# A hybrid encoder layer rewritten: tokens on partitions, and two instruction streams woven into each other

## The chip, the cores and the metric

One Trainium2 chip, all eight NeuronCores, one program on each; core b works on batch element b, and nothing is exchanged between the cores. The metric is the device time of one execution in microseconds, that of the slowest core. Engines are named as in the profile: PE (TensorE, matmul), DVE (VectorE), ACT (ScalarE), POOL (GpSimd), SP (the engine that issues most DMAs).

## The reference

One encoder layer and a final norm on x of 8 x 4096 tokens x 1024 channels, in float32:

```
n = rms_norm(h, norm_mix);  proj = n @ w_in              # 5376 columns, split into ten parts
o = gla(q, k_f, log f_f, v) + reversed gla(q, k_b, log f_b, v)   # 4 heads, 128 x 128 state, chunks of 64
o = rms_norm_per_head(o) * hg_norm * silu(g_r);  y_rec = o @ w_br_rec
y_att = window_gqa_sink(rotary(q_a), rotary(k_a), v_a) @ w_br_att   # 8 heads, 2 kv heads, |i-j| <= 128
h += (sigmoid(gate_r) * y_rec + sigmoid(gate_a) * y_att) @ w_out
n = rms_norm(h, norm_mem);  h += softmax((n @ w_q) K^T / 16) V @ w_o     # K, V from 256 memory rows, 4 heads
n = rms_norm(h, norm_ffn);  u, g = split(n @ w_up)       # 2 x 2816 columns
h += (silu(conv3(g) + conv_b) * u) @ w_down;  out = rms_norm(h, final_norm)
```

The recurrence per token t is S_t = diag(f_t) S_{t-1} + k_t v_t^T and o_t = S_t^T q_t with k = 1 - f and f = lb + (1 - lb) sigmoid(z); both sides of it, forward and backward in time, are summed.

## The kernel before

It works on tiles of 512 tokens, in two passes over the eight tiles of a core. Activations lie with channels on the partitions and tokens along the free dimension (hT, nT: 128 x 8 x 512). The matrix operands are bf16, the sums and the residual float32.

The first pass goes backward over the tiles: it loads x and transposes it by 32 float matmuls (load_x_tile, L560), norms it (rmsnorm: squares L573, a matmul with ones, logarithm L579 and exponential), projects (proj_F, the matmul of L589, 512 columns each), makes keys and values of the window attention and runs the backward recurrence (hgrn_tile). n, silu(q), v and the backward output go to DRAM. Between the passes K and V of the memory are made. The second pass goes forward: x is loaded and transposed again, then come the forward recurrence, the window attention (scores L914, exponential L918), the gates with the two branch projections, the output projection, a norm, the memory attention, a norm, the up-projection with the convolution (taps L1042 to L1044, activation L1025, product L1026), the down-projection, the final norm and a transposition back to token rows. A carry of one column joins neighbouring tiles (L1059).

In hgrn_tile the decays of a tile are scanned (L642), k is transposed (L685), and then eight chunks follow one another: scores, mask, state increment, output, and the update of the state U by L728, four heads each.

Everything stands in one program order; each operation is issued on its engine in that order, and Sched puts a wait before it wherever a buffer's last writer or readers run elsewhere. While a chain of small steps runs, the next dense stage has not been issued yet: no tile's work is interleaved with another's. Eight PSUM banks go round.

Weights lie in DRAM as float32 (wall, 128 rows). At the start POOL copies them to bf16 (wscr) by 42 DMAs that cast, DRAM to DRAM, all through Sched.dma (L96); from there SP streams them through a ring of four slots of 128 x 4096 (ring_next), in both passes, as a fixed list (weight_plan) has them. The casts share four buffers, one per weight group, as their write targets, so that a cast waits for the one before it in its group:

```
bgrp = bufs("wgrp", 4)
...
for g, g_end in enumerate(wbounds):
    ...
        S.dma("pool", wscr_d[:, a:b], wall_d[:, a:b], writes=[bgrp[g]])
```

## Time and profile before

| | |
|---|---|
| time, median of 2 runs | 4493.18 us (4358.73 and 4627.64) |
| span of the profiled execution, slowest core | 4340.4 us |
| PE / DVE / ACT / POOL busy | 72% / 47% / 32% / 1% |
| instructions in the span | 51205 |
| DMA packets of the core | 93070, 470.85 MB |

The span runs from the first to the last instruction of the slowest core; the time also holds what lies around it. Busy shares are those of the span. The profiled execution stands beside the lower of the two times. "PEclk" and "clock" are the share of TensorE's full clock of 2.4 GHz that was granted; half of it is the 1.2 GHz level.

### The profile page before, as it was taken

How to read it: one execution, taken by the hardware profiler on the slowest of the kernel's cores; microseconds unless marked ns; L12 is line 12 of the kernel's file. 1: busy time of each engine (PE TensorE's matmuls, PEld its weight loads, DVE VectorE, ACT ScalarE, POOL GpSimd, SP SyncE). 2: the span in 40 equal slices, each digit the busy share in tenths (PEclk: the TensorE clock that was granted, in tenths of full speed). 3: DMA queues.
4: the chain of work that ended last, by engine and by line, in shares of the span. 5: the costliest groups of instructions: out<-in, count | busy, mean ns of one | idle time of the engine just before them, and what ended most of it. 6: DMA issues, size and time to landing. Idle time of an engine off the chain costs nothing.

```text
span 4340.4 us, 51205 instructions; the slowest of 8 cores (4323.1 to 4340.4 us)
## 1 busy us (share of the span) xinstructions
PE 3130.5 (72%) x15216; PEld 1481.3 (34%) x15216; DVE 2023.1 (47%) x4160; ACT 1380.6 (32%) x2484; POOL 31.2 (1%) x61
## 2 busy tenths in 40 slices
PE   2555566666788578858875897589678957895887
PEld 1323333333333233333333333333333433343333
DVE  1343444444354436453735473547344643555363
ACT  2233333433332332242224232322232233324222
POOL 1000000000000000000000000000000000000000
PEclk7666666667799679968986998599868977996898
DMA  7889832223223222422241234033312432232233
GB/s 149 166 157 167 161 106 96 94 92 129 82 91 120 94 88 88 136 76 97 104 149 37 107 111 151 30 109 127 123 58 94 151 100 74 91 130 82 92 110 120
DMA packets 93070, 470.85 MB, mean 108 GB/s; under 512 B 9604, under 2 KB 9732, under 8 KB 59524
## 3 DMA queue, kind: packets, MB, share of 16 engines
q1 hardware_dynamic: 86756, 424.86, 28.8%
q0 software_dynamic: 6048, 42.73, 7.3%
q8 instruction: 132, 2.16, 0.2%
q14 instruction: 134, 1.10, 0.1%
HBM read 468.34 MB, written 84.67 MB: 127 GB/s over the span
## 4 chain that ended last, share of the span: by engine, by line
PE 50%; DVE 21%; issue 9%; DMA 9%; ACT 8%; DVEq 1%; SPq 0%; ACTq 0%; POOL 0%; POOLq 0%
PE ps L589 36%; DMA sb_xt<-x 4%; DVE sb_PF L1004 2%; DVE sb_X L1026 2%; DVE sb_PF L1043 2%; PE ps L718 2%; PE ps L722 2%; DMA sb_posi<-pos 2%; PE ps L621 2%; DMA out<-sb_ot 1%; PE ps L560 1%; DVE sb_nT L582 1%; ACT sb_PT L918 1%; PE ps L914 1%; DVE sb_PF L1042 1%
## 5 line engine op out<-in xcount | busy, mean ns | idle before, releaser
L589 PE MATMUL ps<-sb_nT,sb_wring 128*128 128x512 bf16 (+1 forms) x6208 | 1486.5, 396 | 157.9 <-DVE sb_nT L582 78.8
L589 PEld LDWEIGHTS ps<-sb_nT,sb_wring 128*128 128x128 bf16 x6208 | 618.4, 101 | 1007.0 <-issue 366.0
L589 PE MATMUL ps<-sb_X,sb_wring 128*128 128x512 bf16 x2432 | 576.7, 395 | 67.5 <-DVE sb_X L1011 30.7
L589 PEld LDWEIGHTS ps<-sb_X,sb_wring 128*128 128x128 bf16 x2432 | 243.4, 101 | 390.4 <-issue 130.9
L573 ACT ACTIVATE sb_B<-sb_hT 128x512 bf16<-128x512 f32 (+2 forms) x272 | 153.0, 604 | 556.1 <-DVE sb_hT L1057 271.5
L560 PE MATMUL ps<-sb_con,sb_xt 128*128 128x128 f32 x512 | 107.8, 388 | 247.2 <-DMA sb_xt<-x 232.2
L582 DVE SCALAR_TENSOR_TENSOR sb_nT<-sb_hT,sb_par,sb_PF 128x512 bf16<-128x512 f32 (+1 forms) x200 | 132.6, 734 | 320.0 <-ACT sb_PF L580 320.0
L685 PE MATMUL ps<-sb_identb,sb_X 128*128 128x128 bf16 x256 | 37.5, 301 | 289.0 <-DVE sb_X L672 289.0
L699 ACT ACTIVATE sb_S<-sb_U,sb_gam 128x128 bf16<-128x128 f32 x504 | 162.5, 390 | 191.1 <-DVE sb_U L728 122.1
L1038 ACT COPY sb_gs<-ps 128x512 f32<-128x512 f32 x176 | 103.2, 586 | 285.6 <-PE ps L589 285.6
L1025 ACT ACTIVATE sb_PF<-sb_PF 128x512 f32<-128x512 f32 x176 | 110.9, 630 | 220.9 <-DVE sb_PF L1044 220.7
L560 PEld LDWEIGHTS ps<-sb_con,sb_xt 128*128 128x128 f32 x512 | 91.9, 206 | 258.2 <-issue 258.2
L920 DVE TENSOR_TENSOR sb_PT<-sb_PT,sb_bandb 128x384 bf16<-128x384 bf16 (+1 forms) x256 | 89.7, 353 | 184.1 <-ACT sb_PT L918 183.3
L1004 DVE RECIPROCAL sb_PF<-ps 128x512 f32<-128x512 f32 x32 | 107.2, 3349 | 134.4 <-PE ps L1001 134.4
L930 PE MATMUL ps<-sb_Vst,sb_PT 128*128 128x65 bf16 x752 | 82.6, 233 | 119.7 <-DVE sb_PT L920 106.4
L1057 DVE TENSOR_TENSOR sb_hT<-sb_hT,ps 128x512 f32<-128x512 f32 x64 | 44.0, 687 | 248.2 <-PE ps L589 248.2
L918 ACT ACTIVATE sb_PT<-ps 128x384 bf16<-128x384 f32 (+1 forms) x256 | 120.1, 483 | 117.6 <-PE ps L914 115.1
L728 DVE SCALAR_TENSOR_TENSOR sb_U<-sb_U,sb_gam,ps 128x128 f32<-128x128 f32 x504 | 142.0, 343 | 24.8 <-PE ps L713 23.3
L969 DVE TENSOR_TENSOR sb_PF<-ps,sb_PF 128x512 f32<-128x512 f32 x64 | 44.3, 692 | 216.9 <-PE ps L589 216.9
L562 ACT COPY sb_hT<-ps 128x512 f32<-128x512 f32 x128 | 72.6, 595 | 227.1 <-PE ps L560 223.3
L1043 DVE SCALAR_TENSOR_TENSOR sb_PF<-sb_gs,sb_par,sb_PF 128x512 f32<-128x512 f32 x176 | 132.2, 751 | 19.0 <-DVE sb_PF L1042 0.9
L1044 DVE SCALAR_TENSOR_TENSOR sb_PF<-sb_gs,sb_par,sb_PF 128x512 f32<-128x512 f32 x176 | 132.1, 751 | 19.0 <-DVE sb_PF L1043 0.9
(169 smaller groups left out, 3467.9 us busy)
## 6 DMA issues: line engine op xcount, KB each, us to landing
sb_wring<-wscr SPq DMA_DIRECT2D x204, 1024.0 KB, 5.5
sb_wring<-wscr SPq DMA_DIRECT2D x72, 704.0 KB, 4.1
sb_wring<-wscr SPq DMA_DIRECT2D x64, 768.0 KB, 4.2
wscr<-wall POOLq DMA_DIRECT2D x40, 1024.0 KB, 12.5
sb_xt<-x SPq DMA_DIRECT2D x64, 512.0 KB, 4.6
out<-sb_ot SPq DMA_DIRECT2D x62, 256.0 KB
ntscr<-sb_nT SPq DMA_DIRECT2D x8, 1024.0 KB, 7.5
obscr<-sb_HG SPq DMA_DIRECT2D x8, 1024.0 KB, 7.6
```

Source lines behind the costliest of these rows:

```text
L560: S.op("pe", lambda e, ps=ps, kk=kk, k=k, sl=sl: e.transpose(ps[:, kk * 128:(kk + 1) * 128], xt[:, sl, k * 128:(k + 1) * 128], cs("ident") ...
L573: S.op("act", lambda e, k=k: e.activation(B8[:, k, 0:N], src(k), AF.Square), reads=[bsrc[k]], writes=[bB[k]])
L582: S.op("dve", lambda e, k=k: e.scalar_tensor_tensor(out(k), src(k), pr(gname, k, k + 1), rs[:, 0:N], ALU.mult, ALU.mult), reads=[bsrc[k], ...
L589: S.op("pe", lambda e, o=o, k=k: e.matmul(ps[:, 0:N], wt[:, o:o + 128], rhs(k), start=(k == 0), stop=(k == nk - 1)), reads=[bwt, brhs[k]], ...
L699: S.op("act", lambda e, hd=hd: e.activation(S16[:, sb_, hd, :], U[:, hd, :], AF.Copy, scale=gam[:, hd, c:c + 1]), reads=[bU[hd], bgam], wr ...
L728: S.op("dve", lambda e, hd=hd: e.scalar_tensor_tensor(U[:, hd, :], U[:, hd, :], gam[:, hd, c:c + 1], psU[:, hd * 128:(hd + 1) * 128], ALU. ...
L918: S.op("act", lambda e: e.activation(PT[:, pi_, s0:s0 + ns, :], ps[:, s0 * 128:(s0 + ns) * 128].rearrange("p (a b) -> p a b", a=ns), AF.Ex ...
L1004: S.op("dve", lambda e: e.reciprocal(rd, psd[:, :]), reads=[bpsd], writes=[brd])
L1025: S.op("act", lambda e: e.activation(c_, c_, AF.Silu), reads=[bc_], writes=[bc_])
L1038: S.op("act", lambda e: e.copy(g_[:, 2:T + 2], psg[:, :]), reads=[bpsg], writes=[bg_])
L1043: S.op("dve", lambda e: e.scalar_tensor_tensor(c_, g_[:, 1:T + 1], cw(1, jf), c_, ALU.mult, ALU.add), reads=[bg_, bpar, bc_], writes=[bc_])
L1044: S.op("dve", lambda e: e.scalar_tensor_tensor(c_, g_[:, 2:T + 2], cw(2, jf), c_, ALU.mult, ALU.add), reads=[bg_, bpar, bc_], writes=[bc_])
```

## The change

The kernel is written anew around a class Prog; layouts, order and part of the algebra change.

- x, the residual, norms and outputs lie with tokens on the partitions (blocks of 128 tokens, H: five block slots). A norm is ACT's square with a sum beside it, two POOL operations on one column (scale and add, power -0.5) and a scaling on DVE; its bf16 result is transposed by eight PE transposes (tr, do_tr). The output needs no transposition.
- The rotated copies of the q and k projections go; the rotation works on swapped columns (rope). Sigmoid and silu become tanh forms. w_q and K, and V and w_o, of the memory attention are multiplied once per core (gen_mem, results in DRAM as wkm and vwo), so that the memory attention is one product for the scores and one for the output.
- The window attention subtracts the row maximum, gets its band mask and sink by further matmuls into the same bank, and transposes the probabilities (up to 96 blocks of 128 x 128 per tile).
- In the recurrence two chunks are handled together (gen_hprep, gen_hloop: pre and main per pair).
- The weights of the first pass are loaded and cast once into SBUF (X1) and stay there; the rest is in chunks of 128 x 2048, contiguous in DRAM, with a ring of seven slots (take, release, pump). The write target of a cast is a buffer of its own per chunk. Casts can be issued one per 128-token block (cast(1) in do_norm and gen_mem); emit empties the whole queue ahead of the first block, so that those calls find nothing left: 7 loads and 56 casts stand on POOL ahead of the first norm.
- The steps of a tile are generators that yield between pieces. weave runs two of them alternately, by their share of estimated PE work: projections of the next tile against the backward recurrence (gen_P1 with gen_H1), memory preparation against gen_A of tile 0, and up- and down-projection of a tile (gen_U, gen_D) against recurrence and window attention of the next (gen_A). gen_M (gates, output projection, memory attention, norms) runs alone with all eight banks; in a weave each stream has four (PX, PY). The convolution gives, per tile, one column that belongs to the tile before and 511 of its own; the last block of a tile is finished with the next one (blocks [-1, 0, 1, 2]), the very last by gen_tail.

The core of the diff; what is left out are the layouts, parameters and the rest of the rewritten steps:

```diff
-            S.dma("pool", wscr_d[:, a:b], wall_d[:, a:b], writes=[bgrp[g]])
...
+    def cast(self, n=1):
         for _ in range(n):
+            if self.castq:
+                nm = self.castq.popleft()
+                self.S.dma("pool", self.wsrc(self.wscr_d, nm), self.wsrc(self.wall_d, nm), writes=[self.bconv[nm]])
...
+    def norm(self, src, bsrc, gain, bgain, out, bout, st, N=D):
+        sap, bst = st
+        self.act(lambda e: e.activation(out, src, AF.Square, accum_out=sap[:, 0:1]), N, bsrc, [bout, bst])
+        self.pool(lambda e: e.tensor_scalar(sap[:, 1:2], sap[:, 0:1], 1.0 / D, EPS, ALU.mult, ALU.add), [bst], [bst])
+        self.pool(lambda e: e.tensor_tensor(sap[:, 2:3], sap[:, 1:2], self.SM[:, 24:25], ALU.pow), [bst, self.bcst], [bst])
+        if gain is None:
+            self.dve(lambda e: e.tensor_scalar(out, src, sap[:, 2:3], None, ALU.mult), N // 2, bsrc + [bst], [bout])
+        else:
+            self.dve(lambda e: e.scalar_tensor_tensor(out, src, sap[:, 2:3], gain, ALU.mult, ALU.mult), N, bsrc + [bst, bgain], [bout])
...
+    def gen_P1(self, ti):
...
+        def do_norm(blk):
...
+            self.hfreed(gb)
+            self.cast(1)
...
+        while self.prep_open:
+            yield "wait"
+        for hd in range(4):
+            w, bw = self.wres(f"fzb{hd // 2}")
+            bk = self.proj_F(PB, w, bw, (hd % 2) * 1024, lambda k: nT[:, k, :], bN)
+            self.act(lambda e: e.activation(self.TH[:, hd, :], self.bank(bk), AF.Tanh, scale=0.5), T, [self.bPS[bk]], [self.bTH[hd]])
...
+        def main(i):
...
+            self.act(lambda e: e.copy(self.S16[:], self.U[:].rearrange("p h v -> p (h v)")), 512, [self.bU], [self.bS16])
...
+        def score(u):
...
+                self.mm(ps[:, s0 * 128:s1 * 128], self.IDB[:], self.BAND[:, s0 * 128:s1 * 128], False, True,
...
+                self.dve(lambda e, i=i: e.tensor_reduce(sap[:, i:i + 1], v, AX.X, ALU.max, negate=True), n, [self.bPS[bk]], [bst])
+                self.act(lambda e, i=i: e.activation(Pt[pi][:, 0:n], v, AF.Exp, bias=sap[:, i:i + 1], accum_out=sap[:, 2 + i:3 + i]), n,
...
+    def gen_U(self, ti):
...
+        def stage2(jf, c, bc, pu):
+            t, bt = TP.get()
+            self.act(lambda e: e.activation(t, c, AF.Tanh, scale=0.5), T, [bc], [bt])
+            self.dve(lambda e: e.scalar_tensor_tensor(t, t, 1.0, c, ALU.add, ALU.mult), T, [bt, bc], [bt])
...
+            self.dve(lambda e: e.tensor_tensor(X[:, jf, 128:639], t[:, 1:T], self.bank(pu)[:, 0:T - 1], ALU.mult), T, [bt, self.bPS[pu]], [self.bXB[jf]])
+            self.pool(lambda e: e.tensor_tensor(X[:, jf, 127:128], t[:, 0:1], self.PRE[:, 2, jf:jf + 1], ALU.mult), [bt, self.bPRE], [self.bXA[jf]])
+            PB.put(pu)
...
+            pg = self.proj_F(PB, wt, bwt, 1024, lambda k: n3[:, k, :], bN)
+            pu = self.proj_F(PB, wt, bwt, 0, lambda k: n3[:, k, :], bN)
...
+            self.act(lambda e: e.activation(c[:, 2:T], g[:, 1:T - 1], AF.Identity, scale=cw(1, jf), bias=self.cb[:, jf:jf + 1]), T, R, [bc])
...
+            self.dve(lambda e: e.scalar_tensor_tensor(c[:, 1:T], g[:, 1:T], cw(2, jf), c[:, 1:T], ALU.mult, ALU.add), T, R + [bc], [bc])
+            self.dve(lambda e: e.scalar_tensor_tensor(c[:, 2:T], g[:, 0:T - 2], cw(0, jf), c[:, 2:T], ALU.mult, ALU.add), T, R + [bc], [bc])
...
+    def weave(self, key, gx, gy, head=0.0):
...
+                pick = 0 if cx / max(tx, 1.0) <= (cy - head) / max(ty - head, 1.0) else 1
...
+        self.castq.extend(n for n, _ in self.tab[7:] if n[0:2] not in ("wk", "wv", "wq", "wm"))
+        self.setup()
+        self.cast(len(self.castq))
...
+        for _ in self.gen_P1(NT - 1):
+            pass
+        for ti in range(NT - 1, 0, -1):
+            self.prep_open = True
+            self.weave(("p1", ti), self.gen_P1(ti - 1), self.gen_H1(ti))
...
+        self.weave(("mem",), self.gen_mem(), self.chain(self.gen_H1(0), self.gen_A(0)))
...
+            for _ in self.gen_M(ti):
+                pass
+            blocks = [0, 1, 2] if ti == 0 else [-1, 0, 1, 2]
+            w = self.chain(self.gen_U(ti), self.gen_D(ti, blocks))
+            if ti + 1 < NT:
+                self.weave(("w", ti), w, self.gen_A(ti + 1), head=12.0)
```

## Rows read from the trace of the kernel before

**Rows 1.** View of the cores: span of core 0 and its mean granted clock.

```profile
core 0: 4340.4 us, clock 0.782
```

**Rows 2.** The page: its first line, and busy time of each engine (part 1).

```profile
span 4340.4 us, 51205 instructions; the slowest of 8 cores (4323.1 to 4340.4 us)
...
PE 3130.5 (72%) x15216; PEld 1481.3 (34%) x15216; DVE 2023.1 (47%) x4160; ACT 1380.6 (32%) x2484; POOL 31.2 (1%) x61
```

**Rows 3.** The page, part 4: shares of the chain that ended last.

```profile
PE 50%; DVE 21%; issue 9%; DMA 9%; ACT 8%; DVEq 1%; SPq 0%; ACTq 0%; POOL 0%; POOLq 0%
```

**Rows 4.** Windows: length; PE, PEld, DVE, ACT, POOL busy; clock; DMA share; GB/s.

```profile
747.00:853.00 106.00, 66.73 (x345) 35.17 (x345) 45.60 (x93) 42.72 (x84) 0.00 (x0) 0.66 0.28 95
2663.00:2695.00 32.00, 18.92 (x77) 9.76 (x78) 6.07 (x12) 8.49 (x13) 0.00 (x0) 0.73 0.59 188
2695.00:2762.00 67.00, 38.14 (x222) 20.32 (x220) 43.00 (x89) 31.53 (x62) 0.00 (x0) 0.65 0.15 52
2762.00:2807.00 45.00, 24.88 (x205) 14.30 (x206) 18.09 (x58) 17.32 (x37) 0.00 (x0) 0.50 0.00 1
2807.00:2850.00 43.00, 43.00 (x193) 19.15 (x192) 15.22 (x22) 10.84 (x17) 0.00 (x0) 0.96 0.42 147
2850.00:2937.00 87.00, 67.80 (x256) 25.00 (x255) 41.46 (x46) 22.36 (x37) 0.00 (x0) 0.90 0.24 85
2937.00:3022.00 85.00, 81.73 (x364) 35.00 (x362) 68.42 (x171) 27.63 (x45) 0.00 (x0) 0.98 0.38 134
3022.00:3061.00 39.00, 37.86 (x163) 16.54 (x163) 6.91 (x14) 4.89 (x9) 0.00 (x0) 0.91 0.44 156
```

**Rows 5.** Windows of 5 us around the change from up- to down-projection.

```profile
3020.00:3025.00 5.00, 1.86 (x5) 0.65 (x6) 3.89 (x9) 0.63 (x1) 0.00 (x0) 0.70 0.31 127
3030.00:3035.00 5.00, 5.00 (x25) 2.25 (x23) 0.69 (x1) 0.63 (x1) 0.00 (x0) 1.00 0.43 144
```

**Rows 6.** Groups by line and shape: busy us, mean ns, idle before and releasers.

```profile
L573 ACT ACTIVATE sb_B<-sb_hT 128x512 bf16<-128x512 f32 x256 | 148.8, 623 | 545.6 <-DVE sb_hT L1057 271.5 <-DVE sb_hT L1017 151.5 <-PE ps L589 122.7
L728 DVE SCALAR_TENSOR_TENSOR sb_U<-sb_U,sb_gam,ps 128x128 f32<-128x128 f32 x504 | 142.0, 343 | 24.8 <-PE ps L713 23.3 <-PE ps L722 0.5 <-issue 0.3
L1043 DVE SCALAR_TENSOR_TENSOR sb_PF<-sb_gs,sb_par,sb_PF 128x512 f32<-128x512 f32 x176 | 132.2, 751 | 19.0 <-DVE sb_PF L1042 0.9
...
L1026 DVE TENSOR_TENSOR sb_X<-sb_PF,ps 128x511 bf16<-128x511 f32 x176 | 119.5, 679 | 0.5 <-issue 0.4
...
L918 ACT ACTIVATE sb_PT<-ps 128x384 bf16<-128x384 f32 x240 | 114.2, 490 | 110.1 <-PE ps L914 107.6 <-PE ps L930 2.5
...
L914 PE MATMUL ps<-sb_X,sb_KT 64*128 64x128 bf16 x752 | 110.2, 302 | 0.0
...
L642 DVE TENSOR_TENSOR_SCAN sb_HG<-sb_con,sb_HG 128x512 f32<-128x512 f32 x64 | 73.0, 1202 | 0.0
...
L685 PE MATMUL ps<-sb_identb,sb_X 128*128 128x128 bf16 x256 | 37.5, 301 | 289.0 <-DVE sb_X L672 289.0
...
L579 ACT ACT_TABLE_LOAD x17 | 21.8, 1283 | 10.9 <-PE ps L576 10.9
L96 POOL DMA_DIRECT2D wscr<-wall x42 | 21.7, 518 | 513.7 <-DMA wscr<-wall 513.7
...
L1059 POOL COPY sb_hT<-sb_hT 128x8 f32<-128x8 f32 x8 | 1.6, 199 | 3753.0 <-PE ps L831 3753.0
```

**Rows 7.** Timeline of POOL: start us, us, line; the first double and the last cast.

```profile
68.64 1.02 POOL L96 DMA_DIRECT2D wscr<-wall  x2 [8.96 <-DMA wscr<-wall]
...
555.44 0.52 POOL L96 DMA_DIRECT2D wscr<-wall  x1 [10.92 <-DMA wscr<-wall]
```

**Rows 8.** View of the DMA issues: queue, count, KB each, median us to landing.

```profile
wscr<-wall POOLq DMA_DIRECT2D x40, 1024.0 KB, 12.5
...
wscr<-wall POOLq DMA_DIRECT2D x1, 512.0 KB, 6.1
```

More of the change, by code:

```diff
@@ L1 @@
 import numpy as np
-import ml_dtypes
+from collections import deque
 import concourse.bass as bass
@@ L64, in _deps @@
                 self._wait(e, *b.w)
+            if b.excl:
+                for s, v in b.r.items():
+                    if s is not own:
+                        self._wait(e, s, v)
         for b in writes:
@@ new lines, in dma, with inherit @@
+        for wb in writes:
+            wb.w = tok
+            wb.r = {}
+        for rb in reads:
+            rb.r[tok[0]] = tok[1]
+        return tok
+    def inherit(self, new, old):
+        if self.dry:
+            return
+        toks = {}
+        for b in old:
+            for s, v in list(b.r.items()) + ([b.w] if b.w is not None else []):
+                if toks.get(s, 0) < v:
+                    toks[s] = v
+        for b in new:
+            for s, v in toks.items():
+                if b.r.get(s, 0) < v:
+                    b.r[s] = v
```

2147 lines of the change are left out of this document (1257 added, 890 removed).

## The prediction, made before the changed kernel ran

> **What bounds the kernel now.** I first compared the cores: the slowest spans 4340.4 us at a mean granted clock of 0.782 [rows 1], and the fastest 4323.1 [rows 2], so one core can be read for all. The busy line gives TensorE 72% and VectorE 47% [rows 2], and the chain that ended last is TensorE for only half of its length, the rest being VectorE, ScalarE, DMA and issue [rows 3]. So no engine is full on average, and the question goes to the stages. I cut one tile of the second pass (2663 to 3078 us, 415 us) at its stage boundaries [rows 4]. Two kinds of stage show. Gates, up-projection and down-projection fill TensorE (43.0 of 43, 81.7 of 85, 37.9 of 39 us) at a clock of 0.91 to 0.98. Loading and transposing x, the recurrence and the window attention take 32 + 67 + 45 = 144 us with TensorE a little over half busy, VectorE 19 to 64% and ScalarE 27 to 47%: chains of small steps that hand over from engine to engine, nothing full. In them the clock is 0.73, 0.65 and 0.50. The small rows show why the two belong together: after the last activation TensorE waits, the clock falls (0.70), and 8 us into the dense work it is 1.00, the 2.4 GHz level [rows 5]. The 0.50 of the attention is the 1.2 GHz level throughout. A tile of the first pass has the same weakness: 106 us, TensorE 63% busy, clock 0.66 [rows 4]. That makes the chains the target of a change that fills them.
>
> **The change, part by part.** Terms are per tile of 512 tokens.
>
> *Work removed.* Float transposes of x and of the output (96 per tile) go or become 32 + 64 bf16 ones; the rotated copies of the q and k projections (64 matmuls) go; the memory attention loses its q projection, denominator and output projection to two folded products. A matmul of 512 columns costs 43.00 / 193 = 0.223 us in the gates stage at clock 0.96 [rows 4]; I use that wherever TensorE is dense. Per tile of the second pass the 512-column matmuls fall from 1108 to 1008. That is 100 x 0.223 = 22 us, small beside the 144 us of chains.
>
> *gen_M, alone (gates, three dense products, softmax).* 192 + 3 x 64 = 384 matmuls x 0.223 = 86 us. 96 bf16 transposes: 37.5 / 256 = 0.15 us each in the chain stage at 0.65 [rows 6], nearer half of that at the dense level, 0.08 x 96 = 8. Joints: gates to product 2 us, into the scores 1, and at the end the last norm (residual, square, two POOL operations, scaling, transpose) with nothing behind it, 6. Together 103 us. The stages that it replaces took 43 + 87 = 130 us.
>
> *The weave (gen_U, gen_D against gen_A of the next tile).* TensorE: up 352 x 0.223 = 78.5, down 176 x 0.223 = 39.2, projections 96 x 0.223 = 21.4. The small steps of gen_A: 144 transposes x 0.08 = 11.5; 64 score and band matmuls of 384 columns x 0.167 (the 0.223 scaled to columns) = 10.7, where now a 128-column score costs 110.2 / 752 = 0.147 at the low clock [rows 6]; 32 sink columns x 0.08 = 2.6; 24 value products = 5.4; 80 recurrence matmuls x 0.08 = 6.4. Sum 175.7 us, the floor. VectorE: up 22 x (3 x 0.751 + 0.679 + 0.158) = 68 us, as the row of the up stage has now (68.4) [rows 4, 6]; gen_A 4 x (1.202 + 3 x 0.751 + 0.17) for the decay, 4 x (1.7 + 4 x 0.343) for the chunk pairs, about 17 for rotary, norms and gating, 32 x 0.75 for the softmax, together 68; down 11. Sum 147. ScalarE, at 0.6 us per 512 columns and 0.49 per exp [rows 6]: 22 x 2.0 for the up-projection, 62 for gen_A, 4 for the down part, 110. So the floor is TensorE's, but during the up-projection VectorE has 68 + 36 = 104 us of work against TensorE's 116, both in order, with two PSUM banks freed only by VectorE's last step. Today a VectorE that is 80% busy there already stretches 78.5 to 85 us. I take 20% on that part (140), 64 for the down part and 3 for the ramp: 207 us. The ends: 176 if nothing stalls, and 85 + 39 + 67 + 45 = 236 if the streams only add up [rows 4]. 207 lies midway because neither row shows two streams at once. In-order queues are the added wait here: behind a TensorE matmul that waits for a bank of gen_U stand the matmuls of gen_A, and the other way round.
>
> *Tile of the second pass:* 103 + 207 = 310 us, now 415. Seven of these 2170; the eighth has nothing to weave: 103 + 85 + 39 + 5 = 232.
>
> *First pass.* Its weights stay in SBUF, and the next tile's projections run beside this tile's recurrence. Engine work per tile: TensorE 96 x 0.223 + 32 x 0.11 + about 130 small ones x 0.146 = 44 us at the low clock; VectorE 4 x 3.6 for the decay, 12 for the chunk pairs, 12 for norms and copies, 38; ScalarE about 55 of its 512-column steps, 36. The single buffers TH and SG make a loop: decay preparation (4 heads x 3.6 us of VectorE, mixed with the norms, near 30), then the eight projections that refill them (64 matmuls, 14 to 28 us). I take 60 us; the ends are 44 and today's 106 [rows 4]. Seven woven tiles 420.
>
> *Start, memory, tail.* The first tile is not woven: 45 us until POOL is through its queue and 45 of work, 90. The memory stage has three free ring slots, of which gen_A holds two for most of it, so its 16 weight chunks come one at a time: landing 6.1 us for 512 KB [rows 8] plus 3 of use, 150 us (ends 98, TensorE's own work, and 240 at 12.5 + 2.5 per chunk). Tail (twelve chunks for one block, last norm and store) 25.
>
> *The casts.* The old kernel issues all 42 at the start too, but they share four buffers, so each waits for the one before: POOL waits 513.7 us between them [rows 6] and issues the last at 555 us, and only where a group changes go two out back to back, 1.02 us for both [rows 7]. The new one has a buffer per chunk: 56 casts and 7 direct loads, 63 x 0.52 = 33 us of POOL. Behind them on POOL stand the two operations of the first norm, hence the 45 us above. No cast is needed before gen_A, some 500 us later, so the spreading or not of them is hidden by the first pass; x loads share the DMA engines with them, whose share is 0.28 in a first-pass tile without casts [rows 4].
>
> *Small operations on POOL.* Every norm now passes through two of them. The trace has only a copy of 8 elements, 0.20 us [rows 6]; bounds 0.1 to 2 us, taken as 0.3. In gen_M two dense blocks (7 us) cover a norm of about 4 us.
>
> *Activation tables.* A load costs 1.283 us, 17 before the logarithm alone [rows 6]. Tanh replaces sigmoid and silu; no row shows it. Either every switch between tanh and exp costs a load (44 per weave, 56 us of ScalarE: 110 + 56 still fits in 207) or none does; I take none. The Trainium skill (ScalarE: Activation LUTs, section Table sets: the hidden batching unit) puts exp and tanh into one set and exp with ln into another, which would leave two loads per logarithm step; no run here shows it yet.
>
> *Sum:* 90 + 420 + 150 + 2170 + 232 + 25 = 3087 us of span. The profiled execution spans 4340.4 where the lower of the two times shown is 4358.73, 18 us outside the span; the median, 4493.18, is the mean of that and 4627.64. I sum against the profiled execution: 3105 us.
>
> **The rivals.**
>
> *The streams do not overlap* (20%). In-order queues couple them and the weave costs 236: 7 x 29 = 203 more, 3308 us. For it: today's up stage already loses time to VectorE at 80%; against it: in the 144 us of chains every engine has room.
>
> *POOL blocks* (8%). If the queue takes only a few transfers, POOL stays in its 63 issues until they land, 63 x 6.1 = 384 us, and the first norm waits: 340 more, 3445 us. For: POOL waits over 500 us between its casts today; against: those waits follow from the shared buffers, and the double issue shows none.
>
> *A lower clock in dense work* (9%). The lowest clock of a dense stage here is 0.91, of the down-projection; at that level instead of 0.96 the 270 us of dense work per tile (94 + 176) cost 15 more, 8 x 15 = 120, 3225 us. Against: the 5 us row at 1.00 with all eight cores in the same program [rows 5]. The Trainium skill (TensorE: Matmul & The Clock Gate, Part 1) states that three or more cores of a die in dense matmuls are held at 13/16 of full clock; by that figure, as an estimate, the dense work would grow by 0.96 / 0.81, 50 us per tile, and the time to 3505 us. The row at 1.00 does not agree, but the new kernel is denser for longer than any row.
>
> *The streams fill the array* (10%): weave 185, gen_M 98, first pass 45, memory 120: 2770 us.
>
> *POOL's small operations decide* (3%), slower than before. 160 norms and scalings with two POOL operations each stand in chains, 320 operations. The cover hides some 1.5 us of each; at 5.4 us each the excess is 320 x 3.9 = 1250 us and the gain is gone; at 6 us the time is 4545. For: no row prices a power on POOL; against: its copies take 0.2 us.
>
> That the queuing of the casts changes nothing is not a rival but my forecast: it is worth under 45 us.
>
> **How the numbers follow.** The forecast has 50%: 3105, its own spread 2960 to 3260 from the ends of weave and first pass. The range 2830 to 3450 takes in the rivals up to the blocked POOL and leaves out most of the filled array, the slow case and the forecast's thin ends, under 2 in 10. A measurement of this kernel tells about 2% from no change; only the last rival, and odd sums of the others, reach that: faster 96%, within it 1%, slower 3%.
>
> **What would show it.** Steps right: windows of 310 us per tile, a clock near 1.0 through the weave, TensorE over 80% busy in it, first-pass tiles near 60 us, POOL free by 45 us, table loads in the tens. Wrong: a POOL that issues for hundreds of us, PSUM waits in the up part beyond 25 us per tile, table loads in the hundreds, dense rows at a clock of 0.8 to 0.9, or a memory stage beyond 240 us.

## The result and the profile after

The changed kernel takes 4047.6 us (two runs, 4047.5 and 4047.8), the kernel before 4358.7 at best: ratio 0.927, 95% interval 0.917 to 0.936. It is faster, but 940 us above the 3105 that I predicted and 600 above the upper end of the range. In the table of experiments the time of a kernel is the median of its undisturbed runs, since over a third of the executions here had one die at a lower clock.

The page of the changed kernel, slowest core (core 4): busy line, shares of the chain that ended last, and five groups (busy us, mean ns of one, idle of the engine before them and its releaser).

```profile
span 4046.7 us, 48956 instructions; the slowest of 8 cores (4038.1 to 4046.7 us)
...
PE 2767.8 (68%) x13884; PEld 1270.5 (31%) x13884; DVE 1828.0 (45%) x3523; ACT 1530.0 (38%) x3347; POOL 289.8 (7%) x805
...
PE 36%; DVE 24%; ACT 16%; issue 14%; POOL 4%; another core or an unknown queue 3%; DMA 1%; DVEq 1%; ACTq 1%; POOLq 0%; SPq 0%
...
L535 PE MATMUL ps<-sb_NTB,sb_ring 128*128 128x512 bf16 x4096 | 1076.9, 420 | 151.3 <-DVE sb_car L1405 142.6
...
L1127 ACT ACTIVATE sb_XN<-ps,sb_st 128x385 bf16<-128x385 f32 (+1 forms) x256 | 147.8, 577 | 335.2 <-DVE sb_st L1126 314.4
...
L1402 DVE SCALAR_TENSOR_TENSOR sb_tmp<-ps,sb_pars,sb_tmp 128x511 f32<-128x511 f32 x176 | 131.6, 747 | 177.6 <-ACT sb_tmp L1401 170.1
...
L1404 ACT COPY sb_car<-ps 128x2 f32<-128x2 f32 x176 | 28.2, 160 | 384.0 <-DVE sb_tmp L1403 384.0
L535 PE MATMUL ps<-sb_KT,sb_QT 64*128 64x384 bf16 (+1 forms) x256 | 89.0, 348 | 108.7 <-ACT sb_XN L1127 108.3
```

Beside the busy line of before [rows 2] TensorE fell from 72 to 68%, though the change was to fill it: its busy time fell by more than the span (3130.5 to 2767.8 us), at a mean clock of 0.84 instead of 0.78. Beside the chain of before [rows 3] TensorE's share fell from 50 to 36%; ScalarE's doubled to 16. And the groups name the pair: ScalarE sits idle 384 us ahead of a copy of two columns (L1404) until VectorE is done, VectorE 170 us ahead of its convolution taps until ScalarE is done. TensorE waits 143 us for a PSUM bank of the up part (until L1405) and 108 us for one of the attention scores (until L1127).

By stage, as [rows 4] has it for before: a stretch under the casts, a later first-pass tile, the memory stage; of one tile of the second pass the gates, the rest of gen_M, the head of the weave (gen_A alone), the woven up part, the woven down part; last the up part of the eighth tile, which has nothing to weave.

```profile
250.00:300.00 50.00, 9.08 (x42) 4.50 (x39) 14.11 (x24) 7.71 (x18) 2.40 (x9) 0.57 0.99 123
528.00:610.00 82.00, 43.54 (x260) 22.42 (x260) 36.51 (x70) 32.44 (x62) 5.00 (x17) 0.77 0.20 64
781.00:1021.00 240.00, 136.55 (x772) 72.15 (x773) 97.27 (x218) 112.30 (x244) 19.82 (x47) 0.68 0.39 87
1803.00:1842.00 39.00, 39.00 (x177) 17.51 (x176) 15.76 (x22) 8.62 (x15) 0.33 (x1) 0.97 0.63 203
1842.00:1914.00 72.00, 54.13 (x306) 26.89 (x305) 30.43 (x55) 30.43 (x62) 5.85 (x16) 0.93 0.40 137
1914.00:1925.00 11.00, 11.00 (x44) 4.64 (x43) 0.01 (x1) 4.59 (x7) 0.00 (x0) 0.84 0.45 150
1925.00:2125.00 200.00, 129.97 (x642) 58.26 (x640) 117.97 (x233) 86.29 (x212) 12.27 (x44) 0.86 0.21 68
2125.00:2194.00 69.00, 57.00 (x283) 24.59 (x284) 26.21 (x57) 24.50 (x55) 6.38 (x10) 0.87 0.36 110
...
3882.00:3980.00 98.00, 88.35 (x368) 33.39 (x369) 66.73 (x110) 46.34 (x111) 4.26 (x23) 0.97 0.36 116
```

The work terms came in near their sizes: in the woven up part TensorE is busy 130 us (forecast 116) and VectorE 118 (forecast 104), ScalarE 86. The length did not: 200 us where I had 140, with no engine over 65%; the whole weave takes 11 + 200 + 69 = 280 where I had 207. A tile of the second pass takes 391.6 us (mean of the four distances between the third and the seventh start of the gates), forecast 310. The first gates start at 1022.8 us, forecast 660. So the miss has two parts: 363 us ahead of the second pass, and 580 in its seven woven tiles (3773.2 - 1022.8 = 2750 us, forecast 2170). What was gained on the kernel before is some 24 us per tile in each pass: 106 to 82 us in the first, 415 to 391.6 in the second.

The second part is read from one turn of the weave: an up block (L1399 to L1405 of this block; L1381 to L1385 of the block before) and an attention unit (L1126 to L1150). Timeline: start, duration, engine, line, idle before and releaser.

```profile
1700.08 3.61 PE L535 MATMUL ps<-sb_NTB,sb_ring 128*128 128x512 bf16 x16
1700.60 0.16 ACT L1404 COPY sb_car<-ps 128x2 f32<-128x2 f32 x1 [1.79 <-DVE sb_tmp L1403]
1700.69 0.63 ACT L1381 ACTIVATE sb_tmp<-sb_tmp 128x512 f32<-128x512 f32 x1
1700.86 0.16 DVE L1405 COPY sb_car<-ps 128x1 f32<-128x1 f32 x1 [0.35 <-ACT sb_car L1404]
...
1701.43 0.69 DVE L1382 SCALAR_TENSOR_TENSOR sb_tmp<-sb_tmp 128x512 f32<-128x512 f32 x1 [0.41 <-ACT sb_tmp L1381]
...
1702.83 0.55 DVE L1126 TENSOR_REDUCE sb_st<-ps 128x1 f32<-128x385 f32 x1
...
1703.47 0.59 ACT L1127 ACTIVATE sb_XN<-ps,sb_st 128x385 bf16<-128x385 f32 x1 [1.47 <-DVE sb_st L1126]
...
1704.25 0.56 DVE L1126 TENSOR_REDUCE sb_st<-ps 128x1 f32<-128x385 f32 x1 [0.87 <-ACT sb_XN L1127]
...
1704.90 0.58 ACT L1127 ACTIVATE sb_XN<-ps,sb_st 128x385 bf16<-128x385 f32 x1 [0.75 <-DVE sb_st L1126]
...
1705.67 0.17 DVE L1135 RECIPROCAL sb_st<-sb_st 128x2 f32<-128x2 f32 x1 [0.87 <-ACT sb_XN L1127]
...
1707.23 0.75 DVE L1402 SCALAR_TENSOR_TENSOR sb_tmp<-ps,sb_pars,sb_tmp 128x511 f32<-128x511 f32 x1 [0.73 <-ACT sb_tmp L1401]
1708.08 0.75 DVE L1403 SCALAR_TENSOR_TENSOR sb_tmp<-ps,sb_pars,sb_tmp 128x510 f32<-128x510 f32 x1
1708.92 0.16 ACT L1404 COPY sb_car<-ps 128x2 f32<-128x2 f32 x1 [1.79 <-DVE sb_tmp L1403]
...
1709.33 1.89 PE L535 MATMUL ps<-sb_NTB,sb_ring 128*128 128x512 bf16 x8 [1.27 <-DVE sb_car L1405]
```

From one copy L1404 to the next 8.3 us pass. VectorE and ScalarE take turns: each step waits for what the other has just been given, 0.35, 0.41, 0.87, 0.87, 0.73 us on VectorE, 1.79, 1.47, 0.75 on ScalarE, and TensorE waits at the end of the row for a bank. Some of these waits carry no value: the copy L1404 reads a bank that VectorE also reads, and the program lets only one engine at a time read a bank; the second maximum waits for the first exponential because both write one statistics buffer.

The first part shows at POOL and in the DMA queues. POOL's timeline has the 56 casts and the first norm's two operations:

```profile
10.19 27.19 POOL L96 DMA_DIRECT2D wscr<-wall  x56
37.45 0.18 POOL L520 TENSOR_SCALAR sb_st<-sb_st 128x1 f32<-128x1 f32 x1
37.85 0.57 POOL L521 TENSOR_TENSOR sb_st<-sb_st,sb_sm 128x1 f32<-128x1 f32 x1 [0.21 <-POOL sb_st L520]
```

POOL is free at 37 us, as forecast. The transfers are not. DMA queues (packets, MB, share of 16 engines) and x loads (KB each, median us from issue to landing), first for 100 to 330 us, then for 450 to 700 us:

```profile
q0 software_dynamic: 1424, 22.55, 88.7%
q1 hardware_dynamic: 1575, 6.83, 10.1%
...
sb_H<-x SPq DMA_DIRECT2D x6, 512.0 KB, 103.9
...
q1 hardware_dynamic: 3438, 16.11, 19.1%
...
sb_H<-x SPq DMA_DIRECT2D x11, 512.0 KB, 4.0
```

Casts and loads moved about as many packets, 1424 and 1575, but a cast's packet holds an engine 0.887 x 16 x 230 / 1424 = 2.3 us (for 15.8 KB) and one of the loads' queue 0.24 (for 4.3 KB), so the casts had 89% of the engines and an x block took 104 us instead of 4. The Trainium skill (DMA: Bandwidth & Descriptors, section Queues, rings and completion order) says that a DMA engine goes round its queues packet by packet; the two counts agree with that.

### The profile page after: what moved, and what is told of

It reads as the page before. It is cut to its first block, busy times and chain, and to the rows that moved or that the text cites. A ratio compares the mean times of both kernels' runs of the same rounds, so it can differ in the third digit from the quotient of the medians.

```text
span 4046.7 us, 48956 instructions; the slowest of 8 cores (4038.1 to 4046.7 us)
## 1 busy us (share of the span) xinstructions
PE 2767.8 (68%) x13884; PEld 1270.5 (31%) x13884; DVE 1828.0 (45%) x3523; ACT 1530.0 (38%) x3347; POOL 289.8 (7%) x805
## 4 chain that ended last, share of the span: by engine, by line
PE 36%; DVE 24%; ACT 16%; issue 14%; POOL 4%; another core or an unknown queue 3%; DMA 1%; DVEq 1%; ACTq 1%; POOLq 0%; SPq 0%
PE ps L535 35%; DVE sb_tmp L1403 3%; DVE sb_tmp L1402 3%; DVE sb_tmp L1382 2%; ACT sb_tmp L1381 2%; ACT sb_tmp L1399 2%; DVE sb_st L1126 2%; DVE sb_tmp L776 2%; DVE sb_H L1253 2%; ACT sb_XN L519 1%; ACT sb_tmp L1051 1%; ACT sb_XN L1127 1%; ACT sb_QS L1296 1%; DVE sb_tmp L779 1%
## 5 line engine op out<-in xcount | busy, mean ns | idle before, releaser
L535 PE MATMUL ps<-sb_NTB,sb_ring 128*128 128x512 bf16 x4096 | 1076.9, 420 | 151.3 <-DVE sb_car L1405 142.6
L535 PEld LDWEIGHTS ps<-sb_NTB,sb_ring 128*128 128x128 bf16 x4096 | 422.0, 106 | 744.7 <-issue 391.7
L535 PE MATMUL ps<-sb_ring,sb_X 128*128 128x512 bf16 x1408 | 333.9, 389 | 16.2 <-DVE sb_X L1479 12.0
L1127 ACT ACTIVATE sb_XN<-ps,sb_st 128x385 bf16<-128x385 f32 (+1 forms) x256 | 147.8, 577 | 335.2 <-DVE sb_st L1126 314.4
L535 PE MATMUL ps<-sb_ring,sb_NTB 128*128 128x512 bf16 x1024 | 266.9, 414 | 2.4 <-DMA sb_ring<-wscr 2.4
L1126 DVE TENSOR_REDUCE sb_st<-ps 128x1 f32<-128x385 f32 (+1 forms) x256 | 140.0, 547 | 257.8 <-PE ps L535 145.1
L535 PE MATMUL ps<-sb_X,sb_NTB 128*128 128x512 bf16 (+1 forms) x512 | 148.2, 470 | 153.1 <-ACT sb_NTB L679 105.6
L535 PEld LDWEIGHTS ps<-sb_ring,sb_X 128*128 128x128 bf16 x1408 | 134.2, 100 | 180.1 <-issue 44.1
L1404 ACT COPY sb_car<-ps 128x2 f32<-128x2 f32 x176 | 28.2, 160 | 384.0 <-DVE sb_tmp L1403 384.0
L1399 ACT ACTIVATE sb_tmp<-ps,sb_pars 128x510 f32<-128x510 f32 x176 | 135.4, 769 | 38.8 <-PE ps L535 38.6
L1403 DVE SCALAR_TENSOR_TENSOR sb_tmp<-ps,sb_pars,sb_tmp 128x510 f32<-128x510 f32 x176 | 131.7, 748 | 19.3 <-DVE sb_tmp L1402 0.9
```

The source lines that it names most:

```text
L535: self.pe(lambda e: e.matmul(out, lhsT, rhs, start=start, stop=stop, **kw), n, r, w, inc)
L1126: self.dve(lambda e, i=i: e.tensor_reduce(sap[:, i:i + 1], v, AX.X, ALU.max, negate=True), n, [self.bPS[bk]], [bst])
L1127: self.act(lambda e, i=i: e.activation(Pt[pi][:, 0:n], v, AF.Exp, bias=sap[:, i:i + 1], accum_out=sap[:, 2 + i:3 + i]), n, [self.bPS[bk], ...
L1399: self.act(lambda e: e.activation(c[:, 2:T], g[:, 1:T - 1], AF.Identity, scale=cw(1, jf), bias=self.cb[:, jf:jf + 1]), T, R, [bc])
L1403: self.dve(lambda e: e.scalar_tensor_tensor(c[:, 2:T], g[:, 0:T - 2], cw(0, jf), c[:, 2:T], ALU.mult, ALU.add), T, R + [bc], [bc])
```

## Experiments

All kernels are the changed one with the edits shown. "First gates" is the start of the first gate's activation, where the second pass begins; "per tile" is the mean of the four distances between the third and the seventh start of the gates; both are of the slowest core.

| run | edit | time, us | first gates | per tile |
|---|---|---|---|---|
| changed kernel | | 4047.6 | 1023 | 391.6 |
| e1 | casts one per block | 3981 | 939 | 391.6 |
| e6 | casts two per block | 3936 | 911 | 392.4 |
| e2 | carry copy first | 3879 | 1017 | 369.5 |
| e3 | own statistics | 3965 | 1003 | 383.4 |
| e4 | second pass in series | 4136 | 1013 | 406.2 |
| e7 | banks five and three | 4071 | 1020 | 395.0 |
| e5 | e2 + e3 + two more orders | 3844 | 999 | 368.4 |
| e8 | e5 + e6 | 3739 | 900 | 367.8 |
| f1 | e2 + e3 + e6 | 3701 | 900 | 361.9 |
| e9 | f1 + late normalisation and transposes | 3815 | 908 | 378.9 |
| f2 | f1 + up block in pieces | 3817 | 893 | 372.9 |
| f3 | f2 + attention in pieces | 3756 | 900 | 360.8 |
| f4 | f3 + recurrence in pieces | 3727 | 900 | 360.2 |
| e10 | no maximum in the window attention | 3925 | 994 | 379.8 |
| e11 | e9 + no maximum, one statistics buffer | 3747 | 894 | 371.9 |
| e12 | e11 + late output scaling | 3790 | 893 | 379.6 |
| f5 | f1 + no maximum | 3594 | 884 | 348.2 |
| f6 | f5 + decays first in the first pass | 3524 | 820 | 346.9 |

My theory on entering: the weave is set by handovers between ScalarE and VectorE in program order, and the burst of casts costs the start. The rivals: work or clock bounds the weave, TensorE is short of banks, and the casts are hidden.

**The casts (e1, e6).**

```diff
         self.setup()
-        self.cast(len(self.castq))
...
             self.hfreed(gb)
-            self.cast(1)
+            self.cast(2)                 # e6; one in e1
```

> The burst at the start is taken away: the casts go out one per 128-token block, as the calls in the steps have them, the order of everything else is unchanged. If the burst costs the start (56 casts hold the DMA engines for some 330 us and the x loads starve), tiles of the first pass should take 82 us from the first woven one on, the fourth group of first-pass norms should start near 330 us instead of 446, and the time should fall by 80 to 130 us (3920 to 3970). If the casts are hidden by the first pass, as the prediction had it, the time stays within 1% of 4048.

> As the run with one cast per block, but two, so that all 56 are out before the memory stage. With one per block the gates of the first tile began 84 us earlier, though the first pass ended 134 us earlier: the memory stage took 52 us longer, with the last casts and its own weight loads on POOL's queue. If the casts in the memory stage were the cause, both gains remain: 130 us less than the changed kernel, 3900 to 3930. If two casts per block starve the x loads of the first pass again, no better than one per block: 3965 or more.

In e1 the first pass ends 134 us earlier (647 against 781 us), but the memory stage grows. Its window in e1, core 0, then in e6, core 5:

```profile
647.00:939.00 292.00, 135.33 (x768) 71.73 (x779) 97.27 (x218) 112.63 (x245) 32.29 (x71) 0.66 0.64 116
```

```profile
670.00:911.00 241.00, 136.80 (x775) 71.83 (x776) 97.31 (x218) 112.82 (x244) 19.78 (x47) 0.69 0.40 91
```

292 us against the 240 of the changed kernel: 24 casts go out in it, 16 of them on POOL between its 16 weight loads. So e1 comes out 66 us faster (two runs, 3969 and 3994), which neither forecast had. With two per block the stage is 241 us again and the second pass starts 112 us earlier than in the changed kernel; the time falls by 111. So the burst costs 111 us against two casts per block. That is 6 us short of what I had expected of e6: the first woven tile of its first pass still takes 106 us, in e1 83, in the changed kernel 154. Some 8 of the 111 us lie ahead of the first decay scan (77 us in e6, 85 in the changed kernel), where POOL's 27 us of issuing hold the first norm back; the others go with the transfers. Neither the number of casts nor the DMA share matters by itself (0.92 in e6 from 250 to 300 us, with the later tiles at 82 us), nor is each slow load a loss: an x block of e6 lands in 34 us (median, 0 to 330 us). With five block slots and a norm every 82 / 4 = 20 us a load has an estimated 80 us until it is needed; 104 us is over that and 34 under it. This is argued, not tested.

**Handovers, one at a time (e2, e3), and none of the weave (e4).**

```diff
+            self.act(... self.CAR[:, jf, 0:2], g[:, T - 2:T] ...)   # e2: ahead of VectorE's taps
             self.dve(... c[:, 1:T], g[:, 1:T], cw(2, jf) ...)
             self.dve(... c[:, 2:T], g[:, 0:T - 2], cw(0, jf) ...)
-            self.act(... self.CAR[:, jf, 0:2], g[:, T - 2:T] ...)
...
-            st = self.STY.get()                                     # e3: one per head
+            sts = [self.STY.get() for _ in range(2)]
...
-                self.weave(("w", ti), w, self.gen_A(ti + 1), head=12.0)
+                for _ in self.chain(w, self.gen_A(ti + 1)): pass    # e4
```

> In the up part ScalarE copies the two carry columns right after its three convolution steps instead of behind VectorE's two taps, on which it now waits 2.2 us per block (384 us in all). Theory of the handovers (ScalarE and VectorE wait for each other in program order, and these waits set the pace of the woven part): at least the 0.35 + 0.41 us that VectorE then waits per block are saved, 154 woven blocks x 0.8 = 120 us, at most the whole 2.2, 340 us: 3710 to 3930. Rival (the woven part is set by work, VectorE's or TensorE's, or by the lower clock): under 30 us.

> The two heads of an attention unit get a statistics buffer each, so that the second maximum does not wait for the first exponential; two reciprocals of one column replace one of two (0.17 us more of VectorE per unit). Theory of the handovers: the 0.87 us wait per unit goes, 112 woven units x (0.87 - 0.17) = 80 us, up to 100: 3950 to 3970. Rival (work sets the pace): no gain, or 112 x 0.17 = 19 us slower.

> No weave in the second pass: up- and down-projection of a tile run alone, then recurrence and attention of the next tile. Up and down alone took 98 + 45 us in the last tile. If the weave overlaps as planned (its streams hide each other), the series costs 60 us or more per tile, over 4450 in all. If in-order handovers eat the gain (the rival of the prediction, streams that only add up), the series comes within 3% of 4048, on either side.

Moving one copy of two columns by two instructions takes 22 us off every tile, 168 in all, with the same work on every engine; the instruction itself is busy for 28 us in the whole program. e3 gives 8 us per tile, 83 in all. Both lie in the intervals of the theory; if work had set the length, neither would have gained anything.

The series is the sharpest reading. Per tile it costs only 15 us more than the weave; its up part, down part and gen_A of the next tile, core 3:

```profile
1920.00:2012.00 92.00, 85.11 (x356) 32.33 (x356) 63.90 (x105) 44.75 (x108) 3.84 (x20) 0.98 0.36 118
2012.00:2068.00 56.00, 47.96 (x220) 21.31 (x220) 15.71 (x21) 13.59 (x23) 8.75 (x12) 0.99 0.51 156
2068.00:2214.00 146.00, 77.67 (x392) 34.48 (x392) 66.91 (x164) 55.79 (x142) 6.55 (x16) 0.62 0.14 50
```

92 + 56 + 146 = 294 us against 280 woven. So the weave hides some 15 us of two streams of 148 and 146. The streams only add up, which was a rival of the prediction; but the rival's price (236) was too low, since it took 67 + 45 us for gen_A from the old kernel and the new gen_A alone needs 146. Two things follow. A tile in series takes 406 us where the old kernel's took 415, so the new steps by themselves are hardly shorter. And e4 at 4136 us still lies 223 below the kernel before (4358.7): of the 311 us that the change gained, the weave of the second pass brought 88.

**Banks (e7).**

```diff
-        self.PX = Slots("PX", [0, 1, 2, 3])
-        self.PY = Slots("PY", [4, 5, 6, 7])
+        self.PX = Slots("PX", [0, 1, 2, 3, 4])
+        self.PY = Slots("PY", [5, 6, 7])
```

> The first stream gets five PSUM banks and the second three, in place of four and four; order as in the changed kernel. Rival theory (TensorE is held by the banks of the up part: it waits 143 us for the step that frees one): up to 140 us less, 3900 to 3990. Theory of the handovers: ScalarE and VectorE set the pace whatever the banks, within 30 us of 4048.

24 us slower. The two groups of TensorE's waits for banks in e7, of the up part and of the scores, core 6:

```profile
L535 PE MATMUL ps<-sb_NTB,sb_ring 128*128 128x512 bf16 x3983 | 1064.0, 424 | 57.4 <-ACT sb_car L1404 24.9 <-DVE sb_car L1405 9.7 <-issue 6.7
...
L535 PE MATMUL ps<-sb_KT,sb_QT 64*128 64x384 bf16 (+1 forms) x256 | 91.3, 357 | 134.1 <-ACT sb_XN L1127 70.3 <-ACT sb_TH L1154 41.7 <-DVE sb_SG L1064 21.5
```

The wait for the up part's banks fell from 143 us to 35 and nothing was gained, so four banks for the up part did not set the pace of the changed kernel. But the bank came from the other stream, whose scores now wait 134 us instead of 109. That eight banks are too few for both streams is therefore not excluded.

**More orders (e5, e8, e9, f1).** e5 adds to e2 and e3 two moves that looked as safe:

```diff
             pg = self.proj_F(...); pu = self.proj_F(...)
+            if pend is not None:
+                stage2(*pend)          # ahead of this block's taps
...
+                if 1 <= k <= nu:
+                    soft(units[k - 1]) # one step later
                 if k < nu:
                     score(units[k])
-                    soft(units[k])
```

> The two changes of order already tried together (carry copy first, own statistics per head), and two more: the last steps of the block before (tanh, silu, product) are issued before the taps of this block, and the normalisation of an attention unit is issued one step later, when its exponentials are long done. Work, engines and banks stay. Theory of the handovers: 22 + 8 us per tile as measured for the first two, 22 x 0.79 = 17 for the wait of the taps and 16 x 0.87 = 14 for that of the reciprocal, 61 us per tile, 7 tiles 430, less where a next wait takes over: 3620 to 3760. Rival (behind the first two waits the work of VectorE or the banks of TensorE bound the weave): only the 30 per tile, 3830.

> The four changes of order and two casts per block together. The one acts on the second pass, the other on the start, so the gains should add: the time of the run with the order alone less 130 us, 3490 to 3640. If the faster second pass runs into the casts or into weight loads, less.

> Carry copy first, own statistics per head, two casts per block, and in the attention a unit is normalised behind the next unit's maxima and transposed a step later still, so that neither VectorE nor TensorE meets a value that was just issued; the order of the last steps of an up block is again that of the changed kernel. If the run with all four orders gave its gain back because normalisation and the steps after the tanh stood behind work that they need not wait for, this one keeps the 30 us per tile of the first two and adds 16 x 0.87 = 14: 3610 to 3680. If something else bounds the weave by now: like the four orders with two casts, 3720 to 3760.

> Control: only the two orders that had each shown a gain alone (carry copy first, own statistics) and two casts per block. If their gains add, 30 us per tile below the run with two casts alone (3932): 3700 to 3730. If they share a gain, near the larger alone, 22 per tile: 3760 to 3790.

e5 missed its forecast: 23 us per tile instead of 61. At 3844 us it lies near the 3830 of its rival, that work or banks bound the weave behind the first two waits; but f1 and f5 come below it, so it was no floor. The control f1, with the first two orders only, gives 29.7, close to the sum of their single gains (22.1 and 8.2); so the two further moves cost 6 us. The reciprocals no longer wait for exponentials, but they stand behind the taps, and TensorE's transposes wait for them (PE's waits in one tile of e5, in all, times, longest):

```profile
PE ps L1150 <- DVE sb_st L1136: 19.4, 6, 6.6
```

4.3 us in the control. e9, which was to mend that, lost 17 us per tile against the control and missed both of its forecasts; why is open. e8 confirms that gains at the start and in the weave add: 105 us less than e5 at the same 368 per tile, of the 111 that e6 gained alone. It missed its interval, which was built on e5's.

**Pieces (f2 to f4).** The theory by then: a turn of the weave is one round trip, because an up block's matmuls, ScalarE and VectorE steps are issued in one piece.

```diff
             self.release(sl)
+            yield
             c, bc = TP.get()
...
+            if pend is not None:
+                pend = stage1(*pend)   # tanh of the block before
+            yield
             self.dve(... taps ...)
```

> The control with two more yields in an up block: its matmuls, its ScalarE steps (convolution, carry, tanh of the block before) and its VectorE steps become three pieces, so that steps of the other stream are issued between them. Theory of the turn: now every turn of the weave is one round trip, since the next small step of the other stream stands on VectorE behind the up block's steps, these wait for the block's matmuls (3.6 us) and for ScalarE (1.9 us), and TensorE waits for that small step; with the pieces apart 2 to 4 us per block go, 22 x 2 to 4 = 44 to 88 us per tile, 3100 to 3420. Rivals: the work bounds the weave, or waits of the attention and of the recurrence itself do: within 60 us of the control.

> As the run before, and an attention unit becomes pieces too: score matmuls; maxima and exponentials; normalisation. Theory of the turn: the 0.87 us and the wait for the scores also go, 10 to 25 us per tile less than with the up block's pieces alone, 70 to 170 in all. If the up block's round trip was the whole of it: no difference.

> As the run before, and the steps of the recurrence (scaling of k and q, transposes and scores, mask; copy of the state, products, update) become pieces as well, in both passes. Theory of the turn: the recurrence has four such steps per tile of some 14 us each in the weave of the second pass, and 2 to 4 us of each are waits for what was just issued: 10 to 30 us per tile less there, and up to 10 per tile in the first pass. If TensorE's own work now sets the weave: no difference to the run before.

This theory fell as I had put it. f2 is 11 us per tile slower than the control, outside both of its forecasts. f3 is 12 per tile below f2, as expected of it, and f4 1 below f3, the forecast of its rival; both are only level with the control (and lose in the first and last woven tile, 393 and 392 us in f3). PE's longest wait in one tile, first of f2, then of the control:

```profile
PE ps L535 <- DVE sb_car L1412: 44.3, 19, 7.4
```

```profile
PE ps L535 <- DVE sb_car L1405: 16.2, 10, 5.2
```

A block that is cut into pieces holds its banks longer, and now the second half of the next block's matmuls waits for them. All other waits of TensorE in the same two windows of 240 us fell from 40 to 16 us: the pieces did take waits away, and the banks added 28. The loop through TensorE was not removed, it moved. Pieces with five banks for the up part were not tried, so that the banks alone cost f2 its gain is not shown.

**Work in the chain (e10, e11, e12, f5).** The window attention's exponential without subtracting the row maximum:

```diff
-                self.dve(... tensor_reduce(sap[:, i:i + 1], v, AX.X, ALU.max, negate=True) ...)
-                self.act(... activation(Pt[pi][:, 0:n], v, AF.Exp, bias=sap[:, i:i + 1], ...) ...)
+                self.act(... activation(Pt[pi][:, 0:n], v, AF.Exp, ...) ...)
```

> The changed kernel with one thing left out: the window attention's exponential is taken without subtracting the row maximum (256 reductions of 0.55 us on VectorE, 112 units in the weave and 16 before it). Theory of the handovers: the exponential starts when TensorE is done, and per unit the 0.87 us wait and the two reductions (1.1 us) leave the chain that runs through ScalarE and VectorE: 16 x 1.97 = 31 us per tile, 200 to 250 us in all, 3800 to 3850. If VectorE's chain is not what the attention waits for: 0 to 60 us, 3990 to 4050.

> The order with late normalisation and late transposes, carry copy first, two casts per block, and no maximum in the window attention. If handovers and the work that stands in them set the pace, the two reductions per unit save another 10 to 17 us per tile against the same order with the maximum: 70 to 130 us less than that run. If by now TensorE (some 200 us of work in the weave of 255) sets it, no difference.

> As the run before, and in the recurrence the scaling of a pair's output, for which VectorE waits 3.6 us on squares of ScalarE and two steps of POOL, is issued one step later: 4 x 3.6 = 14 us per tile if it was on the path, 8 tiles 110 us at most; nothing if VectorE's idle time there is hidden by TensorE or ScalarE.

> The control of the last series (carry copy first, own statistics, two casts per block) and the maximum of the window attention left out. Leaving it out took 129 us from the changed kernel, part of it the 8 us per tile that own statistics also bring. If handovers set the weave, the rest remains: 129 - 7 x 8 = 70 us less than the control, 3610 to 3650. If the control's weave is by now bound by TensorE, no difference: 3690 to 3710.

e10 gains 122 us, 11.8 per tile and 29 ahead of the first gates: about half of what I had expected, between the two forecasts. On top of the control it is worth 13.7 per tile, 107 in all (f5), more than forecast; that the chain through the maximum decides more once the other handovers are gone is a guess. It takes work as well as a handover away, so it does not tell the two apart. e11 has the same edit in the late order: 7 us per tile and 68 in all off e9, at the foot of its interval. It is still 24 per tile above f5, of which the shared statistics buffer may be a part. e12 missed altogether: VectorE's four waits of 3.6 us for POOL are gone from its trace, but TensorE waits 9.8 us once for the last of the scalings, which now stands later, VectorE's wait ahead of its taps grows from 41 to 63 us, and a tile is 8 us longer. Which of the two costs the 8 us is not shown. The woven up part of the control, core 5, then of f5, core 6:

```profile
1748.00:1918.00 170.00, 123.34 (x626) 55.92 (x623) 113.08 (x238) 81.73 (x210) 11.44 (x41) 0.88 0.23 76
```

```profile
1700.00:1861.00 161.00, 119.86 (x595) 54.75 (x605) 103.47 (x218) 79.37 (x207) 11.63 (x41) 0.86 0.23 78
```

TensorE goes from 65% busy in the changed kernel to 73 and 74%, at a clock that stays near 0.87: the part was shortened by 39 us without the clock.

**The first pass (f6).**

```diff
-            self.weave(("p1", ti), self.gen_P1(ti - 1), self.gen_H1(ti))
+            self.weave(("p1", ti), self.gen_P1(ti - 1), self.gen_H1(ti), head=10.0)
```

> As the run before, and in the woven tiles of the first pass the first steps of the decay preparation (logarithms and the first head's scan, by 10 us of estimated cost) are issued ahead of the next tile's norms. If these tiles (82 us, forecast 60, engines under 55% busy) are long because norms and decays stand behind each other in ScalarE's and VectorE's queues, 3 to 8 us per tile, 20 to 55 in all. If the loop decay, projections, decay (single buffers for tanh and silu) sets them, no gain or some us lost, since the norms then come later.

A woven tile of the first pass falls from 82 to 75 us, core 7:

```profile
304.00:379.00 75.00, 36.98 (x260) 20.69 (x260) 36.32 (x70) 32.50 (x62) 10.21 (x25) 0.77 0.69 127
```

VectorE and ScalarE have the same work as in the 82 us tile, so the order of norms and decays was part of its length. The whole gains 70 us, beyond the forecast of 20 to 55: six of the seven woven tiles give 7 each, and the first, which the casts lengthen, falls from 107 to 76 us. f6 is the best version that I ran: 3524 us, ratio to the kernel before 0.813 (0.810 to 0.816); it leaves out the maximum. f1, which computes everything, is at 0.847 (0.833 to 0.862).

## Why the prediction was wrong

The span came to 4046.7 us, the sum had 3087. By its own steps:

- *Weave, the step that failed:* "I take 20% on that part (140)". The up part took 200. The 20% were taken, not worked out, with VectorE's load in mind; the loads were near (VectorE 118 us, forecast 104; TensorE 130, forecast 116). With the head of 11 us and the down part at 69 (64 forecast) the weave is 73 us too long per tile, 511 of the 580. What the runs showed in its place: waits of ScalarE's and VectorE's in-order queues for each other. e2 and e3 removed 30 us per tile of them by order alone; leaving out the maximum, work and handover together, was worth 14 more. The other 29 us per tile are not traced to a cause. That in-order queues couple the streams I had named as the added wait, but only as a TensorE matmul that waits for a bank of the up part; e7 took most of that wait away and gained nothing.
- *Its upper end:* 236 for streams that do not overlap took the old kernel's 67 + 45 us for gen_A. e4 measures 146 for it alone; with that the end is 85 + 39 + 146 = 270 and the time 3105 + 7 x 63 = 3546, outside the range before any other miss.
- *gen_M:* 111 us, forecast 103. TensorE's work was right (39.0 + 54.1 = 93 us, forecast 94), the joints are 18 us instead of 9.
- *The casts:* "hidden by the first pass" failed. The issuing was right (POOL free at 37 us). I looked for a consumer of the casts, and the loss was mostly at their neighbours on the DMA engines: 111 us (e6) with the 8 of POOL's issuing.
- *First pass:* 82 us per tile, forecast 60; 154 us in seven tiles. The engines' work was right (43.5, 36.5 and 32.4 us against 44, 38 and 36). The loop of single buffers that I had put first was not tested by itself; the order of norms and decays is worth 7 of the 22 (f6). The other 15 stay open.
- *Memory stage:* 240 us, forecast 150. I had it bound by weight chunks. The series shows gen_A alone at 146 us, and H1 of tile 0 runs ahead of it in the same stream: a chain of some 200 us, in which the weights are hidden. Two runs support it: e3 and e10 shorten only gen_A's attention and leave the stage's weights alone, and from the end of the first pass to the first gates they take 231 us and 221 to 225 us on four cores, the changed kernel 241 to 248. How much of the 90 us is that chain is not shown.

Together 580 + 111 + 154 + 90 us and 25 of small terms make the 960. That the kernel was faster was forecast at 96%, but of the 311 us gained only 88 came by the weave in the second pass (e4), where I had put 203 between the weave and streams that only add up. Of the signs that I had named, 392 us per tile, a clock of 0.86 and a TensorE 65% busy in the weave speak against the forecast; the bank waits pass my 25 us per tile only with both streams counted (in the weave of the tile shown, 1925 to 2194 us, 22 for the up part and 17 for the scores). Right were: POOL's small operations (0.19 and 0.55 us; the rival that they decide is out), table loads in the tens (33: 16 before the logarithm, 17 elsewhere, so not at every switch between tanh and exp), the down part, the eighth tile with the tail (274 us, forecast 257), and the clock of dense work: the gates run at 0.97 on the slowest core and at 1.00 on the other seven in the same window. The Trainium skill (TensorE: Matmul & The Clock Gate, Part 1) has 13/16 of full clock once three cores of a die run dense matmuls; the rows at 0.97 and 0.98 do not agree. In the weave, where TensorE is 65% busy, the row shows 0.86.

## What to carry to other kernels

Two instruction streams woven in program order can cost as much as the two in a row (280 us against 294 here), with no engine near full. Look in the trace for pairs of engines that take turns, and first for waits that carry no value (a bank that two engines read, a statistics buffer that two heads share): these two gave 30 us per tile. Try orders one at a time and with a control, since those that look as safe moved the tile from 22 us shorter to 17 longer. Price the serial case of the new streams themselves, from their own chains, before taking a credit for overlap. And a transfer that nobody waits for can still delay a neighbour that is waited for: count whose packets stand beside it.

## What was not expected of the hardware

- With casts queued, a 512 KB load landed in 104 us instead of 4.0, at nearly equal packet counts: packets of 2.3 us (15.8 KB) against 0.24 us (4.3 KB).
- A one-column activation that reads a bank (L1400) takes 351 ns where 510 columns (L1399) take 769, and each accumulated sum adds a read of 193 ns on ScalarE (256 of them behind the exponentials alone, 49 us). I had put ScalarE's part of an up block at 2.0 us; by its rows it is 0.77 + 0.35 + 0.35 + 0.16 + 0.63 = 2.26.
- A power on four columns costs POOL 1.02 us (L1054), on one column 0.55 (L521).
- The Trainium skill (PSUM — Partial Sum Buffer, section PSUM bank collisions raise a hardware error) states that two engines may not touch one bank at a time in the same partitions. The program keeps to that, which is why the copy L1404 waits for the taps. No run here lets them overlap; in e2 the exclusion stays and the order alone takes 22 us off a tile.
